# MLP down products by Strassen's algorithm: all up chunks first, then seven block products in two sweeps

### Which function is being tuned?

```python
def sqrelu_mlp(x, w_up, w_down):
    return jnp.square(jax.nn.relu(x @ w_up)) @ w_down

# in the block, for each layer:
x = layer_norm(ALPHA * x + mix, ln_gain[layer, 0], ln_bias[layer, 0])
x = layer_norm(ALPHA * x + sqrelu_mlp(x, mlp_w_up[layer], mlp_w_down[layer]), ln_gain[layer, 1], ln_bias[layer, 1])
```

### What does the change do?

All 32 up quarters of an MLP come first; the squared hidden features stay in float32. The down product is then done in 16 units of 256 hidden features. In a unit the hidden block is cut into 2x2 (two halves of the tokens, two 128-feature rows) and the weight block into 2x2 (two 128-feature rows, two halves of the output columns), and seven block products replace eight (Strassen's algorithm with shared sums): P1, P2, P5 and P3 of all units in a first sweep, P6, P4 and P7 of all units in a second. Each block product is two 128-token tiles by three matmuls. The sums that feed them are made in the sweeps. In sweep 1 GpSimd makes for each unit one weight sum (128x512) and four hidden sums (128x256 each). In sweep 2 GpSimd makes two weight sums (128x512), and VectorE the third (`fourth_weights`). The sums and blocks are split into high and low parts by ScalarE and VectorE as weights were. The down weights are loaded twice, once for each sweep. VectorE adds or subtracts the product banks into X, 28 additions for an MLP instead of 16. The layer norm behind an MLP takes tiles 0 and 1 ahead of tiles 2 and 3, and the context's work in `mlp1` is moved.

```diff
-    PARTS = {"mlp0": ((16, 16), (16, 16)), "mlp1": ((16, 16), (16, 16))}
+    UPS, UNITS = 32, 16
+    SWEEP1, SWEEP2 = UPS, UPS + 2 * UNITS
...
+        def room_for(eng, stage, u):
+            q = st(stage, "quarters")
+            if u:
+                eng.wait_ge(quarters, q + UPS if u <= 4 else q + SWEEP1 + 2 * (u - 4) + 2)
...
+        def block_low(dve, stage, x, u):
+            dve.wait_ge(staged_h, staged_at(stage, x, u))
+            if x == "0":
+                hi, lo, _ = (y.rearrange("p (a n) -> p a n", a=2) for y in staged_rows(u, 0))
+                src = wide[:, 2 * u:2 * u + 2, 0:256]
+            elif x == "1":
+                hi, lo, src = staged_rows(u, 1)
+            elif x == "E":
+                hi, lo, src = extra(u), hid_r(2 * u), hid(2 * u)
+            else:
+                hi, lo, src = hid_r(2 * u + 1)[:, 0:256], hid_r(2 * u + 1)[:, 256:512], hid(2 * u + 1)[:, 256:512]
+            nc.vector.tensor_tensor(out=lo, in0=src, in1=hi, op=ALU.subtract).then_inc(staged_l, 1)
...
+        def fourth_weights(dve, stage, u):
+            dve.wait_ge(raw_sums, MLPS.index(stage) * MLP_RAW_SUMS + UNITS + 2 * u + 2)
+            b11, b21 = (raw_unit(u)[:, c:c + 512] for c in (0, 512))
+            nc.vector.tensor_tensor(out=b21, in0=b11, in1=b21, op=ALU.subtract).then_inc(raw_last, 1)
+        def down_low(dve, stage, n):
+            if n < SWEEP2:
+                low_split(dve, nc.vector.tensor_tensor, stage, n)
+                return
+            u, part, wh, wl = down_part(n)
+            dve.wait_ge(w_hi, SPLIT0[stage] + n + 1)
+            nc.vector.tensor_tensor(out=wl, in0=raw_unit(u)[:, part], in1=wh, op=ALU.subtract).then_inc(w_lo, 1)
...
+            def block_sums(stage, gain):
+                tt, i = nc.gpsimd.tensor_tensor, MLPS.index(stage)
+                raw0, hid0 = i * MLP_RAW_SUMS, i * MLP_SUMS
+                def first_weights(u):
+                    Q = SPLIT0[stage] + SWEEP1 + 2 * u
+                    gp.wait_ge(raw_in[(Q // 2) % 2], 16 * (Q // 4 + 1 - SPARED.get(stage, 0)))
+                    b11, b12 = raw_quarter(Q)[:, 0:512], raw_quarter(Q + 1)[:, 0:512]
+                    tt(out=b12, in0=b12, in1=b11, op=ALU.subtract).then_inc(raw_sums, 1)
+                def hidden_sums(u):
+                    n = hid0 + 4 * u
+                    a11, a21 = hid(2 * u)[:, 0:256], hid(2 * u)[:, 256:512]
+                    a12, a22 = hid(2 * u + 1)[:, 0:256], hid(2 * u + 1)[:, 256:512]
+                    s1, s4 = staged_rows(u, 1)[2][:, 0:256], staged_rows(u, 1)[2][:, 256:512]
...
+                    room_for(gp, stage, u)
+                    tt(out=s1, in0=a21, in1=a22, op=ALU.add).then_inc(hid_sums, 1)
+                    gp.wait_ge(staged_l, staged_at(stage, "0", u))
+                    gp.wait_ge(hid_sums, n + 1)
+                    tt(out=a21, in0=a11, in1=a21, op=ALU.subtract).then_inc(hid_sums, 1)
+                    gp.wait_ge(hid_sums, n + 2)
+                    tt(out=a11, in0=s1, in1=a11, op=ALU.subtract).then_inc(hid_sums, 1)
+                    gp.wait_ge(hid_sums, n + 3)
+                    tt(out=s4, in0=a12, in1=a11, op=ALU.subtract).then_inc(hid_sums, 1)
+                def second_weights(u):
+                    n, x = raw0 + UNITS + 2 * u, raw_unit(u)
+                    b11, b12, b22 = (x[:, c:c + 512] for c in (0, 1024, 1536))
...
+                    tt(out=b12, in0=b22, in1=b12, op=ALU.subtract).then_inc(raw_sums, 1)
+                    gp.wait_ge(raw_sums, n + 1)
+                    tt(out=b11, in0=b12, in1=b11, op=ALU.add).then_inc(raw_sums, 1)
+                first_weights(0)
+                if stage == "mlp1":
+                    gp.wait_ge(ada_steps, 128)
+                    gp.dma_start(ctok, A["ctx_2"].rearrange("o (t p) d -> p (o t) d", p=P)).then_inc(s_ctx, 16)
+                hidden_sums(0)
+                for u in range(1, UNITS):
...
+                    first_weights(u)
+                    hidden_sums(u)
+                    if stage == "mlp1" and u == 5:
+                        gpsimd_inputs(gp)
+                for u in range(UNITS):
+                    second_weights(u)
+                    if u == 6:
+                        gain()
...
-            def mlp_products(stage, ada, after):
-                Q, a, v, h = SPLIT0[stage], st(stage, "act"), st(stage, "dve"), st(stage, "hidden")
-                for part, (up, down) in enumerate(PARTS[stage]):
...
+                for n in range(4, UPS):
+                    pe.wait_ge(w_lo, Q + n + 1)
+                    pe.wait_ge(act_out, a + n - 3)
+                    w = [x[:, n % 4, :].rearrange("p (k c) -> p k c", k=KT) for x in (Wh, Wl)]
+                    split_products(G[n % 4][:, :], [(w[0][:, k, :], w[1][:, k, :], XTh[:, k, :], XTl[:, k, :]) for k in range(KT)]).then_inc(quarters, 1)
...
+                for u in range(UNITS - 2):
+                    first_ready(u, 0)
+                    first_block("p1", u, 0)
+                    if u:
+                        first_block("p1", u, 1)
+                    first_block("p2", u, 0)
+                    mm = first_block("p2", u, 1)
+                    if u == 0:
+                        pe.wait_ge(ada_moved, 2 * ada + 4)
+                        mm = first_block("p1", u, 1)
+                    mm.then_inc(quarters, 1)
+                    first_ready(u, 1)
+                    if u == 0:
+                        pe.wait_ge(act_out, a + UPS)
+                    for x in ("p5", "p3"):
+                        for t in range(2):
+                            mm = first_block(x, u, t)
+                    mm.then_inc(quarters, 1)
...
+                for u in range(UNITS - 4):
+                    for x in ("p6", "p4", "p7"):
+                        second_ready(x, u)
+                        if u == 0:
+                            pe.wait_ge(dve_out, v + {"p6": 2, "p4": 6, "p7": 8}[x])
+                        for t in range(2):
+                            mm = second_block(x, u, t)
+                        if x != "p6":
+                            mm.then_inc(quarters, 1)
...
+                        for t in range(2):
+                            mm = second_block(x, u, t)
+                mm.then_inc(quarters, 4)
+                tile0_turned(0)
+                for t in range(2):
+                    for u in (13, 14):
+                        for x in ("p4", "p7"):
+                            second_ready(x, u)
+                            mm = second_block(x, u, t)
+                    if t == 0:
+                        mm.then_inc(prod_done, 1)
+                        tile0_turned(1)
+                        tile1_turned()
+                mm.then_inc(quarters, 4)
...
+                for n in range(UPS):
+                    if n:
+                        down_low(dve, stage, n + 3)
...
+                if stage == "mlp1":
+                    scale_columns()
+                block_low(dve, stage, "1", 0)
+                block_low(dve, stage, "0", 1)
+                for u in range(UNITS):
+                    if u < UNITS - 1:
+                        down_low(dve, stage, 35 + 2 * u)
+                    if u + 2 < UNITS:
+                        block_low(dve, stage, "0", u + 2)
+                    if u + 1 < UNITS:
...
+                    down_low(dve, stage, 36 + 2 * u)
...
+                for u in range(UNITS - 5):
+                    fourth_weights(dve, stage, u + 2)
+                    down_low(dve, stage, SWEEP2 + 3 + 2 * u)
+                    for x in "EA":
+                        block_low(dve, stage, x, u + 2)
+                    down_low(dve, stage, SWEEP2 + 4 + 2 * u)
+                    if u < 4:
+                        t = u // 2
+                        if u % 2 == 0:
+                            dve.wait_ge(prod_done, ends + 1)
+                            dve.wait_ge(dve_out, v + 7 + t)
+                            evacuate(t, 0, P1B[t])
+                            evacuate(t, 1, P1B[t])
...
+                            evacuate(2 + t, 0, P1B[t], first=True)
+                            evacuate(2 + t, 1, P1B[t])
...
-def down_chunks(w, parts):
+def down_chunks(w):
...
+    for r in range(0, w.shape[0], 2 * P):
+        out.append(np.concatenate([w[r + k * P:r + (k + 1) * P, h * 512:(h + 1) * 512] for h in range(2) for k in range(2)], axis=1))
     return out
...
-        up, down = up_chunks(a["mlp_w_up"][i]), down_chunks(a["mlp_w_down"][i], ((0, 16), (16, 32)))
-        mlps.append(up[0:8] + down[0:8] + up[8:] + down[8:])
+        down = down_chunks(a["mlp_w_down"][i])
+        mlps.append(up_chunks(a["mlp_w_up"][i]) + down + down)
```

More of the change, by code:

```diff
@@ L137, in build @@
     st.add("x1", tr=8)
-    st.add("mlp0", quarters=64, act=32, hidden=32, dve=16, ln=28, std=4)
+    st.add("mlp0", quarters=96, act=32, dve=28, ln=28, std=4)
     st.add("x2", tr=8)
@@ L144, in build @@
     st.add("x_ctx", tr=4)
-    st.add("mlp1", quarters=64, act=32, hidden=32, dve=16, ln=52, std=8, norm=4)
```

(183 more changed lines are left out.)

380 lines of the change are left out of this document (258 added, 122 removed), and 3 rows, old and new, of the table ADA_STEPS.

### Where does the old version spend its time?

The page is one execution under the profiler, slowest core; times in us unless marked ns, Lnnn a source line. Parts: engine busy times, 40 slices in busy tenths (PEclk is TensorE's granted clock), DMA queues, the critical chain, the costliest instruction groups (busy, mean ns, idle before and its releaser), DMA issues.

```text
span 1913.1 us, 25510 instructions
## 1 busy us (share of the span) xinstructions
PE 1859.2 (97%) x9628; PEld 1519.7 (79%) x9628; DVE 1174.5 (61%) x2001; ACT 773.4 (40%) x1320; POOL 582.9 (30%) x442
## 2 busy tenths in 40 slices
PE   9999899999999999998999999999999999999997
PEld 7876568788888888866888888889887788888876
DVE  4568857742573542176775257555559788676766
ACT  4246643321332242385342133327445554434342
POOL 1234533100000010183210000115346557676740
PEclk9999999999999999999999999999999999999999
DMA  7321033643453132302255245421211323333344
GB/s 278 120 93 45 1 132 111 224 151 109 135 185 121 67 110 95 104 2 89 89 198 176 91 152 176 159 88 67 88 45 67 110 89 110 115 121 117 112 153 154
DMA packets 39392, 222.29 MB, mean 116 GB/s; under 512 B 5936, under 2 KB 6256, under 8 KB 18928
## 3 DMA queue, kind: packets, MB, share of 16 engines
q1 hardware_dynamic: 27616, 178.94, 26.2%
q0 software_dynamic: 11664, 41.80, 6.7%
HBM read 216.59 MB, written 2.10 MB: 114 GB/s over the span
## 4 chain that ended last, share of the span: by engine, by line
PE 78%; DVE 13%; DMA 3%; ACT 2%; POOL 2%; issue 2%; SPq 0%; POOLq 0%; ACTq 0%; DVEq 0%
PE G L421 35%; PE G L2674 7%; PE G L2560 5%; PE TR L2674 5%; PE OB L2674 5%; PE G L2581 4%; PE TR L421 2%; DMA KS_sb<-ada 2%; PE OB L421 2%; PE G L1717 2%; POOL weights_low L460 1%; PE TR L2560 1%; DVE weights_low L460 1%; PE OB L1717 1%; PE TR L1717 1%
## 5 line engine op out<-in xcount | busy, mean ns | idle before, releaser
L460 DVE TENSOR_TENSOR weights_low<-ring_sb,weights_high 128x1024 fp32r<-128x1024 f32 x206 | 255.8, 1246 | 377.4 <-ACT weights_high L454 377.3
L454 ACT ACTIVATE weights_high<-ring_sb 128x1024 fp32r<-128x1024 f32 (+1 forms) x308 | 316.2, 1032 | 398.6 <-PE OB L2674 131.3
L421 PE MATMUL G<-xt_high,weights_high 128*128 128x512 f32 (+1 forms) x1224 | 451.3, 369 | 2.3 <-issue 1.5
L421 PE MATMUL G<-xt_low,weights_high 128*128 128x512 f32 (+1 forms) x1224 | 449.0, 367 | 0.0
L421 PE MATMUL G<-xt_high,weights_low 128*128 128x512 f32 (+1 forms) x1224 | 448.9, 367 | 0.0
L460 POOL TENSOR_TENSOR weights_low<-ring_sb,weights_high 128x1024 fp32r<-128x1024 f32 (+2 forms) x102 | 245.5, 2418 | 306.7 <-ACT weights_high L454 306.7
L421 PEld LDWEIGHTS G<-xt_high,weights_high 128*128 128x128 f32 x1224 | 228.4, 187 | 43.1 <-issue 3.6
L421 PEld LDWEIGHTS G<-xt_high,weights_low 128*128 128x128 f32 x1224 | 228.4, 187 | 38.6
L421 PEld LDWEIGHTS G<-xt_low,weights_high 128*128 128x128 f32 x1224 | 228.4, 187 | 37.6
L2435 POOL DMA_DIRECT2D KS_sb<-ada x64 | 34.0, 531 | 472.2 <-DVE og_sb L3040 472.2
L2274 DVE SCALAR_TENSOR_TENSOR KS_sb<-G,cols_sb,KS_sb 128x441 f32<-128x441 f32 (+2 forms) x160 | 109.9, 687 | 65.1 <-ACT KS_sb L1991 65.1
(11 more groups left out here) (576 smaller groups left out, 3657.4 us busy)
## 6 DMA issues: line engine op xcount, KB each, us to landing
ring_sb<-chunks SPq DMA_DIRECT2D x155, 1024.0 KB, 4.9
KS_sb<-ada POOLq DMA_DIRECT2D x64, 512.0 KB, 4.7
wide_sb<-x_features SPq DMA_DIRECT2D x4, 512.0 KB, 9.2
X_sb<-slabs SPq DMA_DIRECT2D x1, 2048.0 KB, 13.9
ring_sb<-slabs SPq DMA_DIRECT2D x1, 2048.0 KB, 7.7
rows_sb<-ln_gain POOLq DMA_DIRECT2D x4, 512.0 KB, 5.1
rows_sb<-ln_bias POOLq DMA_DIRECT2D x4, 512.0 KB, 6.0
X_sb<-x SPq DMA_DIRECT2D x4, 512.0 KB, 8.8
```

Source lines behind the costliest of these rows:

```text
L421: mm = nc.tensor.matmul(out, lhsT=a, rhs=b, start=(3 * i + j == 0), stop=(3 * i + j == n - 1))
L454: nc.scalar.activation(quarter_part(weights(stage, n)[0], stage, n), quarter_part(raw_quarter(Q), stage, n), ACT.Copy).then_inc(w_hi, 1)
L460: tt_(out=quarter_part(wl, stage, n), in0=quarter_part(raw_quarter(Q), stage, n), in1=quarter_part(wh, stage, n), op=ALU.subtract).then_in ...
```

### How long did it take before?

| | |
|---|---|
| median of three executions | 1917.28 us (1919.94, 1917.28, 1913.70) |
| span of the profiled execution | 1913.1 us, mean granted TensorE clock 0.993 |
| TensorE busy | 1859.2 us, 97% of the span |
| VectorE busy | 1174.5 us, 61% |
| ScalarE busy | 773.4 us, 40% |
| GpSimd busy | 582.9 us, 30% |
| DMA moved | 222.29 MB, mean 116 GB/s |
| GpSimd busy in `mlp0`'s first down part, 405 to 491 us | 0.0 us |

### Did it help?

Run time went up by 5.1%.

The change made the kernel slower: 2014.26 us (median of four, 2011.66 to 2018.14) against 1915.49 us (median of four, 1913.12 to 1919.94), a ratio of 1.0512 with a 95% interval of 1.0491 to 1.0533, or +98.8 us. The profiled execution took 2012.83 us, with a span of 2011.1 us.

A forecast was written before the change was run, and what follows sets the result against it. TensorE bounds the down product, but VectorE and GpSimd taking turns on SBUF stall it: each MLP gains 45 us and loses 21.8 us, about 25 us slower, 50 us for both, giving 1968 us, between 1905 and 2020 us.

The forecast's parts named there:

- Saving: Down product on TensorE: eight quarters of 5.44 us become seven, 21.8 us off each MLP, 43.5 us off both.
- Turns: Both sweeps: VectorE and GpSimd alternate when both read two SBUF operands; strictly 4.8 us a unit, 77 us for 16 units.
- overlap at a hand-over: Between VectorE and GpSimd instructions: some 0.1 us of each seems to overlap, leaving about 50 us for 16 units.
- the first unit's sums, done ahead: Start of the down product: these sums are done during the up quarters, about 8 us.
- 3 us for the longer end of the layer norm: Layer norm behind an MLP: its longer end adds 3 us, part of the 45 us an MLP gains.
- The strongest way to the other side: Sweeps: TensorE mostly has work in hand, about 8 us of stalls, kernel about 1882 us; faster by over 0.3%: chance 0.15.
- VectorE's own load: Sweeps, rival named with the experiments: VectorE is overloaded by its own work alone; no chance given.
- the chain of waits through GpSimd: Sweeps, rival named with the experiments: the sums cost by their place in the waits; no chance given.
- the second reading of the weights: Sweep 2, rival named with the experiments: the second load of the down weights bounds it; no chance given.

### Why was the prediction right in direction and too low in size?

The forecast was slower, 1968 us; the kernel took 2014.3 us, 98.8 us more than before and not 50 us. (The terms of the forecast, 45 us added and 21.8 us saved in an MLP, give 23 us; it rounded that up to 25.)

**The main cause.** VectorE's subtractions of two SBUF operands and GpSimd's sums, which read SBUF, take turns. GpSimd's sums were replaced by fills, which write zeros to the same tiles and read nothing. They give the same signals in the same order and keep GpSimd about as long busy as the sums would be with nothing beside them (4.59 us beside 4.2 us in a unit of sweep 1). The kernel then took 1919.72 us (one execution) instead of 2014.26 us: the turns, with all that follows from them, cost 94.5 us. A 512-column subtraction by VectorE took 1.22 us beside the sums and 0.68 us beside the fills, and TensorE's unit of sweep 1 fell from 6.89 us to 5.44 us, its own pace. The Trainium skill ("SBUF — State Buffer", section "Who interferes with whom") says that a VectorE instruction with two SBUF inputs contends with a GpSimd instruction that reads SBUF and not with one that only writes it; the sums and the fills here agree on both sides (1.22 and 0.68 us).

**Saving: as forecast.** Seven block products for eight were to save 43.5 us. There are 192 matmuls fewer, and where nothing stalls a unit of 24 takes 5.44 us, as a quarter did.

**Turns: the right mechanism, and near in size in part by luck.** The forecast took 8.0 us of VectorE and GpSimd work in a unit of sweep 1 and 6.3 us in one of sweep 2, took off 0.1 us an instruction for overlap at a hand-over, and so had units of 7.1 and 5.6 us. They took 6.89 and 5.46 us. In sweep 1 the engine that is full is GpSimd, in sweep 2 VectorE. Less 8 us for the first unit's sums, done ahead, the forecast had 42 us of turns in an MLP; the fills show 94.5 / 2 = 47 us. But its parts are further off than their sum. With the fills, sweep 1 of `mlp0` fell from 110.5 to 88.1 us, by 22.4 us. At 6.89 us a unit, 16 units without any lead would give 23.2 us, so the lead was worth about 1 us and not 8. The hand-over between the sweeps, which the forecast gave no price, fell from 7.0 to 2.0 us, and sweep 2 with the end from 99.5 to 81.0 us, 18.5 us where the forecast had 24.

**The term that was far too small: "3 us for the longer end of the layer norm".** The forecast gave all that is not turns 3 us an MLP, 6 us in all. The runs show 98.8 + 43.5 - 94.5 = 48 us. Of these, VectorE's 28 additions into X account for 13.9 us: cutting them to 64 columns took the kernel with fills from 1919.7 to 1905.8 us, and the changed kernel from 2014.3 to 2000.3 us. VectorE has no idle time in the first half of sweep 2, so work that it does there for X comes on top. The forecast left this out: it counted only what VectorE and GpSimd dispute.

The other 34 us stand even with fills and narrow additions (1905.8 us against 1914.7 - 43.5 = 1871.2 us). That trace puts 11.5 us of it in `mlp0`'s sweeps (163.8 us for 152.3 us of matmuls) and 19.3 us in `mlp1`'s (171.6 us); the rest lies outside them. Most of it falls at the ends, where TensorE waits within its order for the norm of tiles 0 and 1 before the last products. In `mlp1` one unit beside the context's layer norm takes 12.25 us against 5.44 us: VectorE does the norm's statistics, then waits 3.3 us for ScalarE, which does the norm before it rounds the next weights. TensorE's granted clock is low in these places too (0.91 and 0.85 in the last 17 to 18 us of the two MLPs, 0.76 in the 14 us around that unit). How much a different order would give back was not tried, so this part of the account is read from one trace and not shown by a change. The end of `mlp0` in the changed kernel (timelines of TensorE, VectorE and GpSimd):

```profile
704.04 0.39 PE L2861 MATMUL G<-hidden_high,hidden_low 128*128 128x512 f32 x1
708.42 1.18 PE L2729 MATMUL OB<-table_sb,X_sb 128*128 128x128 f32 x8 [3.99 <-issue]
...
705.96 2.36 DVE L3620 SCALAR_TENSOR_TENSOR X_sb<-X_sb,rstd_sb,rows_sb 128x1024 f32<-128x1024 f32 x1
...
704.89 2.34 POOL L490 TENSOR_TENSOR weights_low<-ring_sb,weights_high 128x1024 fp32r<-128x1024 f32 x1 [0.42 <-ACT weights_high L484]
```

The profile calls this wait "issue", but it ends 0.1 us after VectorE's last step for tile 1. That step is 1.28 us long for tile 0 and 2.36 us here, beside a GpSimd subtraction for the next stage: a turn once more.

**The strongest way to the other side** was that the turns would fall where TensorE has work in hand and only 8 us of stalls remain, 1882 us. They did not: work in hand does not help when every unit has more to be done in turns (6.89 us) than TensorE has matmuls (5.44 us). Even without the turns the kernel takes 1919.7 us, no faster than before.

**Rivals that fell.** Moving the third weight sum from VectorE to GpSimd made the kernel slower, 2020.3 us, so VectorE's own load is not the main cause; with the fills VectorE has the same instructions, and `mlp0`'s sweeps take 171.1 us instead of 217.0 us for 152.3 us of matmuls. Nor is it the chain of waits through GpSimd, which the fills keep. Loads of 64 KB instead of 1 MB in sweep 2 left it at 2011.3 us, so the second reading of the weights is not.

Account: -43.5 (saved matmuls) + 94.5 (turns) + 13.9 (additions into X) + 34 (the rest, mostly ends of the sweeps and context's norm) = +98.9 us, beside 98.8 us measured. The first term is worked out from the matmuls' number, and the last is what remains then of the kernel with fills and narrow additions, so that the account closes is no proof of its last term.

### What carries over to other kernels?

When work is moved from a full TensorE to VectorE and GpSimd, add up VectorE's instructions with two SBUF operands and GpSimd's instructions that read SBUF, as if they ran on one engine, and compare the sum with the time of the matmuls in the same stretch. Here 8.0 us of such work became a unit of 6.89 us beside 5.44 us of matmuls, and 6.3 us became 5.46 us beside 4.08 us. A wait that the trace puts down to a load may be a wait for the engine that frees the buffer, and one that it calls "issue" may end with another engine's instruction; look what finished just before. And price every piece of work that the full engine gets, the additions of finished banks too, not only the piece in dispute.

### What did the runs show of the hardware that was not expected?

GpSimd fills of the same tiles, 73 us busy in `mlp0`'s sweep 1, cost VectorE nothing measurable: its 512-column subtractions took 0.68 to 0.69 us beside them, as alone. Nor do the turns have to alternate. One sum by GpSimd, 1.30 us alone, took 4.39 us (623.62 to 628.01). Until 626.9 us VectorE did subtractions of two SBUF operands beside it, all at their full speed; then came two additions with one operand in PSUM, and the sum ended 1.2 us after they began. These additions took 0.68 us as elsewhere, so they and the sum did not hold each other up. GpSimd and VectorE there:

```profile
623.62 4.39 POOL L2661 TENSOR_TENSOR ring_sb<-ring_sb 128x512 f32<-128x512 f32 x1
626.78 0.68 DVE L3444 SCALAR_TENSOR_TENSOR X_sb<-X_sb,TR 128x512 f32<-128x512 f32 x1
627.38 0.68 DVE L3446 TENSOR_TENSOR X_sb<-X_sb,TR 128x512 f32<-128x512 f32 x1
```

TensorE lost some of its clock by the stalls: after the 6.7 us wait at the hand-over in `mlp0` its matmuls start 0.43 us apart instead of 0.23 us, at a granted clock of 0.50 (613.9 to 616.5 us), which is 1.2 GHz instead of 2.4 GHz. TensorE after that wait:

```profile
613.93 0.77 PE L2861 MATMUL TR<-weights_high,rows_rounded 128*128 128x512 f32 x1 [6.68 <-DVE X_sb L3444]
614.50 0.63 PE L2861 MATMUL TR<-weights_low,rows_rounded 128*128 128x512 f32 x1
614.92 0.63 PE L2861 MATMUL TR<-weights_high,hidden_high 128*128 128x512 f32 x1
```

Over the whole span the mean granted clock fell from 0.993 to 0.978, while with fills it was 0.990. What the lower clock cost within the stalls' 94.5 us was not separated.
